# Second attention, heads 2 to 7: two projection tiles at a time by seven block products

## The edit

Heads 2 to 7 make their tiles in pairs (q with k, v with z). For a pair, each tile's weights are cut into an upper and a lower half of 8 row blocks, and the tokens into early and late; the eight half products are replaced by seven products (24 matmuls of 256 columns each) of sums of weight halves with sums of input parts. The sums of input parts are formed once, in head 1. Of the four weight sums of a pair one is made on VectorE, three by DMAs that GpSimd issues and that add to what lies in SBUF. Five readings on VectorE and two copies on ScalarE put each pair together. The end of a head (turning, weighing, gate) runs within the next head's products, the last head's within the first recurrence head. The room for the sums costs a spill: heads 0 to 6 go to DRAM and come back during the recurrence, and two parts of the input are saved and restored around the paired heads. The attention loop is unrolled on every engine.

```diff
+        SPLIT_AT = (1, 2, 3, 5, 6, 7, 4)
+        PAIR_FROM = (raw_block(0, 0), raw_block(1, 0), block_sums[1], raw_block(0, 1), block_sums[0], block_sums[1],
+                     raw_block(1, 1))
...
+        def pair_slot_free(eng, q, n):
+
+            if 3 <= n < 6:
+                eng.wait_ge(product_done.sem, product_done.at("pair", q, n - 2))
+            elif q:
+                eng.wait_ge(product_done.sem, product_done.at("pair", q - 1, 7 if n == 6 else n + 4))
+            else:
+                eng.wait_ge(proj_done, tile_no("att", NPLAIN - 1, 2 if n < 2 else 3) + 2)
...
+            def next_pair(q, between=None):
+
+                sp.wait_ge(block_split.sem, block_split.at("pair", q, SPLIT_AT[1]))
+                sp.wait_ge(block_sum.sem, block_sum.at("pair", q, 1))
+                sp.dma_start(raw_block(1, 0), pair_block(q + 1, 1, 0)).then_inc(s_block[2], 16)
+                sp.dma_start(raw_block(0, 0), pair_block(q + 1, 0, 0)).then_inc(s_block[0], 16)
...
+            def pair_product(q, n, hooks=None):
...
+                wh, wl = fast_slot(n, w_hi), fast_slot(n, w_lo)
+                o = (PAIR_FIRST[v], PAIR_SECOND, PAIR_LONG, PAIR_FIRST[v], PAIR_LONG, PAIR_SECOND, PAIR_LONG)[n]
+                for k in range(HALF_K):
+                    c, hi, lo = slice(k * P, (k + 1) * P), pair_hi[n](k), pair_lo[n][:, k, :]
+                    mm(o, wh[:, c], hi, start=n < 3 and k == 0, stop=False, skip_group_check=True)
+                    mm(o, wh[:, c], lo, start=False, stop=False, skip_group_check=True)
+                    last = mm(o, wl[:, c], hi, start=False, stop=k == HALF_K - 1, skip_group_check=True)
...
+            def att_pairs(i):
...
+                pair_product(keys, 0)
+                if i > NPLAIN:
+                    turn_value("att", i - 1, 2, v, QT)
+                pair_product(keys, 1)
+                if i > NPLAIN:
+                    turn_head(i - 1, (0, 1))
+                pair_product(keys, 2)
+                if i > NPLAIN:
+                    turn_head(i - 1, (2, 3))
+                pair_product(keys, 3)
+                pair_product(keys, 4)
+                if i > NPLAIN:
+                    weigh_head(i - 1)
+                pair_product(keys, 5)
+                pair_product(keys, 6)
+                pair_product(values, 0, {2: lambda: square_sum(0)})
+                pair_product(values, 1, {2: lambda: square_sum(1)})
+                pair_product(values, 2, {2: lambda: score(0), 6: lambda: score(1)})
+                pair_product(values, 3)
+                score(2)
+                pair_product(values, 4)
+                score(3)
+                pair_product(values, 5)
+                pair_product(values, 6)
...
+            def att_pairs(i):
...
+                pair_low(values, 1)
+                square_lo("att", i, 0, sq2_hi[:, :], sq2_lo[:, :])
+                pair_low(values, 2)
+                read_pair(keys, 4)
+                pair_normed(i, 0)
+                square_lo("att", i, 1, sq2_hi[:, :], sq2_lo[:, :])
+                pair_low(values, 6)
+                low("att", i, 0, qk2_lo, qkv2, qk2_hi)
+                pair_normed(i, 1)
+                first_keys(i)
+                pair_low(values, 3)
+                read_pair(values, 0)
+                low("att", i, 1, qk2_lo, qkv2, qk2_hi)
...
+            def add_block(dst, q, f, k, landed):
+                pool.dma_start(dst, wt[PAIR0 + 2 * q + f][:, k * BLOCK:(k + 1) * BLOCK], accum_op=ALU.add).then_inc(
+                    s_add[landed], 16)
+
+            def two_sums(q):
+                pool.wait_ge(s_block[2], 16 * q + 32)
+                add_block(raw_block(1, 0), q, 1, 1, 0)
+                pool.wait_ge(s_third, 16 * q + 16)
+                add_block(block_sums[0], q, 1, 0, 1)
+
+            two_sums(0)
+            for q in range(NPAIR):
+                pool.wait_ge(block_split.sem, block_split.at("pair", q, SPLIT_AT[2]))
+                add_block(block_sums[1], q, 0, 1, 2)
+                if q < NPAIR - 1:
+                    two_sums(q + 1)
```

More of the change, by code:

```diff
@@ L48 @@
 NHG = 8
+NPLAIN = 2
+NPAIR = 2 * (NATT - NPLAIN)
 ADA_PIECE = D // 2
@@ L78 @@
     "att": (8, 4),
+    "pair": (NPAIR, 0),
     "hg": (8, 4),
@@ L191, in build @@
         with ExitStack() as early:
+            th_short = sb("th_short", [P, 4, S // 2], F32R, early)
+        with ExitStack() as early:
             sum_hi = sb("sum_hi", [P, S], F32R, early)
@@ L302, in build @@
         quad_done = sem("quad_done")
-        s_x = [sem(f"s_x{n}") for n in range(4)]
+        s_x = [None] + [sem(f"s_x{n}") for n in range(1, 4)]
         s_raw = [sem("s_raw0"), sem("s_raw1")]
@@ L442, in build @@
         own = {n: sem(f"own_{n}") for n in ("act", "dve", "pool")}
[L444 to L449, removed]
+        s_block = s_mem
+        BLOCKS0 = 16 + 16 * NPAIR
+        s_add = [sem(f"s_add{n}") for n in range(3)]
+        s_third = sem("s_third")
+        s_att = sem("s_att")
+        block_sum = Count(sem("block_sum"), pair=1, fast=4)
+        block_hi = Count(sem("block_hi"), pair=7, fast=7)
+        block_split = Count(sem("block_split"), pair=7, fast=7)
+        product_done = Count(sem("product_done"), pair=7, fast=7)
+        corner_copied = Count(sem("corner_copied"), pair=2, fast=1)
         corner_added = Count(sem("corner_added"), fast=3)
-        bank_read = Count(sem("bank_read"), fast=6)
+        bank_read = Count(sem("bank_read"), pair=5, fast=6)
+        s_saved, s_reload = s_first[0:2], s_early[0]
+        RESTORED = 16 * NPAIR + 16
         token_sum = sem("token_sum")
@@ L644, in _ @@
+            loop(sp, "att", att, head=NATT)
+            store_head(NATT - 2)
+            for s, n in ((1, 6), (0, 3)):
+                sp.wait_ge(block_split.sem, block_split.at("pair", NPAIR - 1, SPLIT_AT[n]))
+                sp.dma_start(raw[:, slot("hg", s), :], wt[TILE0["hg"] + s]).then_inc(s_raw[slot("hg", s)], 16)
+            sp.wait_ge(product_done.sem, product_done.at("pair", NPAIR - 1, 2))
             sp.dma_start(starts[:, :], starts_d).then_inc(s_starts, 16)
-            loop(sp, "att", att)
+            load("hg", 0, -1)
@@ L1058, in att @@
                 two, three = lambda: scores("att", i, 2, qk2_hi, qk2_lo), lambda: scores("att", i, 3, qk2_hi, qk2_lo)
-                third, fourth = ({}, {0: two, 2: three}) if isinstance(i, int) else ({14: two}, {1: three})
+                third, fourth = ({}, {0: two, 2: three}) if i == 0 else ({14: two}, {1: three})
                 project("att", i, 2, hooks={**sums,
@@ L1070, in att, with weigh_head, turn_head @@
                                             14: lambda: turn_probs("att", i, 3, tp2[:, 0, :])})
+                weigh_head(i)
+            def weigh_head(i):
                 weigh("att", i, v2_hi[:, :], v2_lo[:, :], turned(tp2_r), p2_lows,
                       qkv2[:, 3, S - P:S], tp2[:, 1, CAUSAL_T[3]:CAUSAL_T[3] + P])
-            loop(pe, "att", att, head=1)
+            def turn_head(i, tiles):
+                for j in tiles:
+                    turn_probs("att", i, j, tp2[:, 0, :])
+            T_SHORT, T_LONG, T_MID = th_short, th_long, th_mid
@@ new lines, in _, with first_recurrence, step @@
+            loop(pe, "att", lambda i: att(i) if i < NPLAIN else att_pairs(i), head=NATT)
+            def first_recurrence():
+                s, done = slot("hg", 0), []
+                def step(k, passes, last=False):
+                    c = slice(k * P, (k + 1) * P)
+                    wh, wl, hi, lo = w_hi[:, s, c], w_lo[:, s, c], act_hi[:, k, :], act_lo[:, k, :]
+                    for w, x in passes(wh, wl, hi, lo):
+                        ins = mm(ps_p[:, s, :], w, x, start=not done, stop=last)
+                        done.append(k)
+                    return ins
+                pe.wait_ge(w_split, tile_no("hg", 0, 0) + 2)
+                pe.wait_ge(evac[s], half("hg", 0, 0) + 1)
+                pe.wait_ge(bank_read.sem, bank_read.at("pair", NPAIR - 1, 4))
+                head = NATT - 1
+                hooks = {0: lambda: turn_value("att", head, 2, qkv2[:, 2, :], QT), 5: lambda: turn_head(head, (0, 1)),
+                         7: lambda: turn_head(head, (2, 3))}
+                for at, k in enumerate(range(HALF_K, KT)):
+                    step(k, lambda wh, wl, hi, lo: ((wh, hi), (wh, lo), (wl, hi)))
+                    if at in hooks:
+                        hooks[at]()
+                pe.wait_ge(s_add[0], RESTORED)
+                for k in range(HALF_K):
+                    step(k, lambda wh, wl, hi, lo: ((wh, hi), (wl, hi)))
+                pe.wait_ge(s_add[1], RESTORED)
+                for k in range(HALF_K):
+                    ins = step(k, lambda wh, wl, hi, lo: ((wh, lo),), last=k == HALF_K - 1)
+                    if k == 4:
+                        weigh_head(head)
+                ins.then_inc(proj_done, 1)
@@ L1584, in att, with value_highs @@
                 value_out("att", i, 2, qkv2[:, 2, :])
```

(159 more changed lines are left out.)

417 lines of the change are left out of this document (353 added, 64 removed).

## What the kernel has to compute

```python
h = _rms(x, norm_g[l]) * (1.0 + scale[:, None, :]) + shift[:, None, :]
proj = h @ w_in[l]                       # 512 x 2048 @ 2048 x 8192
a_q, a_k, a_v, a_z, g_q, g_f, g_i, g_z = jnp.split(proj, offsets, axis=-1)
att = _chunk_attention(a_q.reshape(hs), a_k.reshape(hs), a_v.reshape(hs),
                       q_norm_g[l], k_norm_g[l], rel_bias[l])
att = att * jax.nn.silu(a_z)
hg = _hgrn2(g_q, g_f, g_i, lbs[l], hg_norm_g[l]) * jax.nn.silu(g_z)
y = jnp.concatenate([att, hg], axis=-1) @ w_out[l]
x = x + gate[:, None, :] * y

def _chunk_attention(q, k, v, q_g, k_g, rel_bias):   # 64-token chunks, 8 to the left
    q, k = _rms(q, q_g), _rms(k, k_g)
    scores = q @ k.T * dh ** -0.5 + bias             # causal by chunks, bias by distance
    return softmax(scores) @ v
```

## Where the time went without the edit

| what | value |
|---|---|
| median of 3 runs | 1859.79 us |
| span of the profiled execution | 1857.9 us |
| PE (TensorE matmul) busy | 1851.6 us, 100% |
| PEld (weight load) busy | 1553.5 us, 84% |
| DVE (VectorE) busy | 1285.2 us, 69% |
| ACT (ScalarE) busy | 830.6 us, 45% |
| POOL (GpSimd) busy | 210.6 us, 11% |
| projection matmuls, L729 to L731, 512 columns | 3 x 2080 of 9142 matmuls |
| granted TensorE clock | at full speed in all 40 slices |

### Its profile

How to read it: one execution, slowest core, us unless ns; L and a number is a source line. 1 busy time by engine, 2 the same in 40 slices (tenths; PEclk the granted TensorE clock), 3 DMA queues, 4 the chain that set the end, 5 groups by cost and what they waited for, 6 DMA issues and landing times.

```text
span 1857.9 us, 26478 instructions
## 1 busy us (share of the span) xinstructions
PE 1851.6 (100%) x9142; PEld 1553.5 (84%) x9142; DVE 1285.2 (69%) x1847; ACT 830.6 (45%) x1227; POOL 210.6 (11%) x203
## 2 busy tenths in 40 slices
PE   9999999999999999999999999999999999999999
PEld 8888888888888887887788888888888888888999
DVE  6766678888888877667844444455566666659986
ACT  6543433333333373233644444444555455557333
POOL 3500000000000003443000000000222222111111
PEclk9999999999999999999999999999999999999999
DMA  7344145444444435765222222221212212223442
GB/s 285 113 151 189 68 159 181 172 160 165 178 160 160 179 114 196 247 239 201 87 83 93 93 92 72 93 93 68 85 74 90 90 68 90 79 80 127 150 155 92
DMA packets 52002, 244.85 MB, mean 132 GB/s; under 512 B 5864, under 2 KB 7400, under 8 KB 32624
## 3 DMA queue, kind: packets, MB, share of 16 engines
q1 hardware_dynamic: 51504, 241.02, 36.7%
q10 hardware_dynamic: 448, 3.17, 0.4%
HBM read 235.75 MB, written 8.41 MB: 131 GB/s over the span
## 4 chain that ended last, share of the span: by engine, by line
PE 94%; DVE 4%; issue 1%; ACT 1%; POOLq 0%; DVEq 0%; another core or an unknown queue 0%; ACTq 0%
PE ps_p L729 25%; PE ps_p L731 25%; PE ps_p L730 25%; PE ps_o L894 1%; PE ps_s L1090 1%; PE ps_t L1188 1%; PE ps_t L1189 1%; PE ps_t L1187 1%; PE ps_t L878 1%; PE ps_s L1188 1%; PE ps_s L1187 1%; PE ps_s L1189 1%; PE ps_x L748 1%; DVE act_lo L2238 1%; PE ps_s L868 0%
## 5 line engine op out<-in xcount | busy, mean ns | idle before, releaser
L729 PE MATMUL ps_p<-act_hi,w_hi 128*128 128x512 f32 x2080 | 832.6, 400 | 0.3 <-DVE w_lo L1739 0.3
L731 PE MATMUL ps_p<-act_hi,w_lo 128*128 128x512 f32 x2080 | 812.0, 390 | 0.0
L730 PE MATMUL ps_p<-act_lo,w_hi 128*128 128x512 f32 x2080 | 810.6, 390 | 0.0
L731 PEld LDWEIGHTS ps_p<-act_hi,w_lo 128*128 128x128 f32 x2080 | 390.4, 188 | 85.2
L729 PEld LDWEIGHTS ps_p<-act_hi,w_hi 128*128 128x128 f32 x2080 | 391.0, 188 | 75.2 <-issue 1.2
L730 PEld LDWEIGHTS ps_p<-act_lo,w_hi 128*128 128x128 f32 x2080 | 391.4, 188 | 73.4 <-issue 0.7
L1211 ACT ACTIVATE w_hi<-raw 128x2048 fp32r<-128x2048 f32 x141 | 269.5, 1912 | 270.1 <-PE ps_p L731 251.4
L1734 DVE TENSOR_TENSOR w_lo<-raw,w_hi 128x2048 fp32r<-128x2048 f32 x139 | 318.7, 2293 | 72.2 <-ACT w_hi L1211 60.5
L2029 DVE CUSTOM_DVE_ANT_0 mkv<-mkv,c_all 128x1024 f32<-128x1024 f32 x96 | 146.0, 1557 | 3.3 <-DVE wk L1776 2.9
L2677 POOL TENSOR_TENSOR ssq_a<-ssq_a,wk 128x512 f32<-128x512 f32 x15 | 36.3, 2420 | 724.8 <-ACT wk L1475 724.8
L2697 POOL TENSOR_TENSOR hz<-hqk,hd 128x128 f32<-128x128 f32 x48 | 34.2, 713 | 728.6 <-DVEq L2403 690.0
(11 more groups left out here) (435 smaller groups left out, 2578.5 us busy)
## 6 DMA issues: line engine op xcount, KB each, us to landing
raw<-wt_dram SPq DMA_DIRECT2D x146, 1024.0 KB, 4.8
mkv<-ada_dram SPq DMA_DIRECT2D x96, 512.0 KB, 4.4
raw<-wt_dram SPq DMA_DIRECT2D x20, 512.0 KB, 4.8
qkv<-xT_dram SPq DMA_DIRECT2D x16, 256.0 KB, 2.9
spill_dram<-Y SPq DMA_DIRECT2D x16, 256.0 KB, 2.2
out_dram<-wk SPq DMA_DIRECT2D x15, 256.0 KB, 2.1
Y<-xT_dram SPq DMA_DIRECT2D x3, 1024.0 KB, 10.7
mem_raw<-memT_dram SPq DMA_DIRECT2D x4, 512.0 KB, 11.9
```

Of the source, the lines that this page charges most:

```text
L729: mm(o, wh, hi[:, k, 0:n], start=at == 0, stop=False)
L730: mm(o, wh, lo[:, k, 0:n], start=False, stop=False)
L731: last = mm(o, wl, hi[:, k, 0:n], start=False, stop=at == KT - 1)
```

## Expected

The prediction took TensorE to set the time: 25 us saved by twelve pairs, less 13 us of waits and seams, leaves a gain of about 12 us, so 1848 us, range 1835 to 1863.

## Measured

Run time went up by 0.87%.

The changed kernel took 1876.27 us (median of 4 runs, 1874.61 to 1877.74) against 1859.88 us before: ratio 1.0087, 95% interval 1.0072 to 1.0101. It is 16.4 us slower.

What follows compares the result with a forecast made beforehand.

Steps and rivals of the forecast that it cites:

- What the products save: Paired projection products on TensorE: 20.15 us a pair instead of about 22.3, so twelve pairs save 25 us.
- The load of VectorE: In a paired head, VectorE works about 41 us of 45.8, with fourteen block splits of 1.3 us each.
- The waits: TensorE waits 1.5 to 2 us per head on the q and k to first scores chain, 9 to 12 over six.
- The seams: Forming the token sums in head 1 and restoring the inputs before the recurrence cost 2 to 3 us.
- The adding DMAs: Three weight sums of a pair go to DMAs, with most of a pair's time to land.
- a slower kernel: Waits pass 4.2 us per head as VectorE loses order or an adding DMA lands late; 1871 us at 5.5; chance 0.14.

## Afterwards

### Why the prediction was wrong

The forecast was a gain of 12 us, 1848 us; the kernel took 1876.3, 16.4 us more than before and outside the range.

**The main cause.** Paired heads make TensorE stand still where nothing stood still before, and most of the long standstills are followed by a stretch at half clock. The heaviest are at the turning (transposition) of the previous head's probabilities: two turns stand side by side, and the second waits 1.46 us for a PSUM bank that VectorE reads only after a block split of 1.23 us (the low part of half a weight tile). In four of the five heads with this wait the next product took 4.4 us instead of 2.95. With these two turns alone spread over the next product the kernel took 1863.1 us: 13.2 of the 16.4 us. With two pieces of VectorE's work at the first paired head moved out of TensorE's way besides, it took 1858.8 us, level with before (ratio 0.9999, 0.9989 to 1.0009). That the standstills and not the paired products lower the clock, the kernel before shows: with its four turns put together it waited 1.1 us in each of eight heads, at full clock, and took 1871.8 us; with a second wait of 0.65 us right behind each it took 1882.3 us, and in four heads the clock fell.

**What the products save: right in kind, too high by about a third.** The forecast took 20.15 us for a pair instead of 22.3, so 4.2 us a head and 25 us over twelve pairs. The 192 plain matmuls of a head before do take 44.4 us, 22.2 a pair. But the 336 of a paired head, with the turns spread, took 40.9 us, 20.5 a pair, and the head's other matmuls 5.9 us instead of 5.5. That head lasted 46.8 us without its reported waits, against 49.9 before: 3.1 us saved and not 4.2, about 18.5 us over six heads. Some of the difference is wait that the modelled ends of matmuls hide: spreading the turns took away 1.65 us of reported wait and 2.13 us of the head.

**The load of VectorE: over-sized, and not the bound.** Forecast 41 us a head, measured 36.7: the fourteen block splits took 1.22 us each, not 1.3, and the head's work besides splits, weight sums and readings was 13.0 us, not the 15.6 carried over from the head before. It was the same 36.7 us in the 47.96 us head with spread turns. What counted was which operation stood in front of which.

**The waits: right mechanism, in the main the wrong place, and under-sized.** The forecast put a wait of 1.5 to 2 us per head on the chain from q and k to the first scores; 2.8 us were reported. That chain cost 0.67 + 0.47 = 1.1 us a head; the larger 1.65 us was at the turning of the previous head's probabilities, which the forecast did not name. Postponing the sums and scores of the q and k chain gained nothing (1862.6 against 1863.1 us): the wait came back as 0.9 us at the turning of the values.

**The seams: under-sized.** Forecast 2 to 3 us; measured waits of 1.97 and 1.87 us at the first paired head and of 1.84 and 0.46 us at the start of the recurrence, 6.1 us, with a stretch of low clock at either place.

**The clock: the step that was missing.** The forecast priced a microsecond of waiting at a microsecond. The granted clock over the run was 0.995, which is about 9 us of 1874.6, in six stretches. The Trainium skill, page "TensorE: Matmul & The Clock Gate", section "HAM oscillation — how this bites in real kernels", tells of a kernel that waits for a DMA before each group of matmuls and starts each group at the lower clock. The traces agree in kind, with 4.39 against 2.95 us for the same product after a wait. They differ in length: the page has waits of about 3 to 5 us, and here 1.46 us was enough.

**The sum.** Against the forecast's 25 us saved, 13 us of waits and nothing for the clock stand about 18.5 us saved, 21 us of reported waits and 9 us of low clock. By this estimate the kernel is 12 of the 16.4 us slower; the rest was not told apart, though waits hidden in the modelled ends are part of it.

**The adding DMAs: rightly held harmless.** They land in 5.9 to 8.8 us; as plain DMAs, the sums left out, the kernel took 1876.1 us, the same.

The forecast gave a slower kernel a chance of 0.14, if waits passed the 4.2 us a head that the pairs were to save, because VectorE could not keep the order or an adding DMA landed late. The reported waits were 2.8 us a head and did not pass it; they did so only with the clock's 1.5 us, against a saving of 3.1. VectorE's order was the reason, at 36.7 us of work and not 41, and no adding DMA was.

### What to carry to other kernels

When a kernel with TensorE busy throughout is given fewer columns to stream, walk every cross-engine chain that now stands between two products with nothing beside it, above all turns that alternate over two PSUM banks, and put one product or a few matmuls between their steps. Price a standstill of about 1.5 us at up to twice its length, since half clock behind it cost another 1.4 us here. If a postponed step's wait comes back further down the same chain, postponing gains nothing; a shorter chain or an earlier start, which no run here tried, is what remains.

### What the runs showed of the hardware

- TensorE's granted clock fell from 2.4 to 1.2 GHz behind short standstills: in the changed kernel after a wait of 1.46 us in four of five heads and after waits of 1.97 and 1.84 us, and in the plain kernel after 1.1 + 0.65 us close together in four of eight heads. It stayed at 2.4 behind the fifth wait of 1.46 us and one of 1.87 us, behind eight waits of 1.1 us alone, and behind waits of 0.67 and 0.47 us. So the length of a wait alone does not tell whether the clock falls. Each fall cost about 1.5 us (4.39 against 2.95, 4.42 against 2.82).
- The reported idle time understates a gap: a matmul of 256 columns is shown as 0.28 us long while the next starts 0.12 us after it, so by this estimate some 0.16 us of each gap is hidden in the modelled end.
- A DMA of 512 KB that adds to SBUF landed 1.7 and 3.3 us later than the same one plain (5.9 against 4.2, 8.8 against 5.5), in a stage that moved about 170 GB/s.
